# The up projection of the last layer with seven half-size block products per pair in place of eight

## The edit

The first four pairs are computed as before. For the other 18 pairs the two tiles and the activations are treated as a 2 x 2 block product: channels in two halves, gate and up columns, tokens in two halves of 256. It is formed from seven block products of half size in place of eight (Winograd's variant of Strassen's algorithm). The operands a11, a12, a22 are parts of the weight tiles, s1 to s4 sums and differences of such parts, t1 to t4 those of the activations. The activations are multiplied by gain and `inv` first (`xs`), and the t operands are formed and split once. Weight sums are made by VectorE for each pair; the high parts of the seven operands by ScalarE, the low parts by VectorE, where GpSimd made them. GpSimd goes on with the low parts at the down projection. VectorE adds the products up out of PSUM. A pair uses four banks. The gated results of all pairs are kept in `acts`, and their high and low parts are made at the down projection, in a ring of eight.

```diff
+FRONT = 4
+PLAN = "N" * FRONT + "S" * 18
+NAMES = {"S": ("a11", "s3", "s2", "s1", "a12", "a22", "s4"), "N": ("g0", "g1", "u0", "u1")}
+OPERANDS = [(p, name) for p in range(FRONT, FC) for name in NAMES[PLAN[p]]]
+OPERAND = {o: i for i, o in enumerate(OPERANDS)}
+SEVENS = [p for p in range(FC) if PLAN[p] == "S"]
+SUMS = ("s3", "s1", "s2", "s4")
+SLOTS = 12
+MAIN_SLOTS = 8
+COMBINED = 7
...
-        ffn_xg_hi, ffn_xg_lo = (place(104 + 16 * i, f"ffn_xg_{i}", [P, DC, S], f32r) for i in range(2))
+        ffn_xg_hi, ffn_xg_lo = (place(28 + 16 * i, f"ffn_xg_{i}", [P, DC, S], f32r) for i in range(2))
...
+        acts = place(16, "acts", [P, FC, S])
+        front_gated = place(24, "front_gated", [P, 2, S])
+        xs = place(60, "xs", [P, DC, S])
+        xs_hi, xs_lo = (place(76 + 16 * i, f"xs_{i}", [P, DC, S], f32r) for i in range(2))
+        t_hi, t_lo = (place(108 + 16 * i, f"t_{i}", [P, len(T_NAMES), DC // 2, S // 2], f32r) for i in range(2))
...
+        act_hi, act_lo = (place(108 + 16 * i, f"act_{i}", [P, ACT_RING, S], f32r) for i in range(2))
...
+            for p in range(FRONT, FC):
+                for i in range(RAW):
+                    if p == FRONT:
+                        sp.wait_ge(tile_lo, max(t for t in range(FIRST_OPERAND) if t % RAW == i) + 1)
+                    elif p == FRONT + 1:
+                        sp.wait_ge(norm["ffn"].xg_lo, norm["ffn"].chunks + 2 * DC)
+                    else:
+                        sp.wait_ge(tile_lo, pair_count(p - 2))
+                    landed = odd_loaded[i] if (p - FRONT) % 2 else tile_loaded[i]
+                    sp.dma_start(pair_raw(p, i), stream[TILE["ffn_up"] + 2 * p + i]).then_inc(landed, 16)
...
-            low_tiles(N_TILES, first=TILE["mix"] + 24)
+            low_tiles(FIRST_OPERAND, first=TILE["mix"] + 24)
+            pool.wait_ge(tile_lo, DOWN)
+            for d in range(FC):
+                pool.wait_ge(tile_hi, DOWN + d + 1)
+                s = DOWN_SLOT[d % RING]
+                pool.tensor_tensor(w_lo[:, s, 0:D], raw[:, d % RAW, 0:D], plain(w_hi[:, s, 0:D]),
+                                   ALU.subtract).then_inc(tile_lo, 1)
...
+            def t_high(i):
+                act.wait_ge(n.x_ready, 2 * DC + i + 1)
+                source = xs[:, CHUNKS[(0, 0, 1, 1)[i]], TOKENS[(0, 1, 1, 0)[i]]]
+                act.activation(t_hi[:, i], source, ACT.Copy).then_inc(n.xg_hi, 1)
...
+            def operand_high(p, name):
+                wait_loaded(act, p, int(name in ("s1", "a22", "u0", "u1")))
+                if name in SUMS:
+                    act.wait_ge(summed, sum_count(p, name))
+                freed = slot_freed(OPERAND[p, name])
+                if freed:
+                    act.wait_ge(tile_used, freed)
+                else:
+                    act.wait_ge(n.summed, DC - 1)
+                act.activation(operand(p, name)[0], operand_raw(p, name), ACT.Copy).then_inc(tile_hi, 1)
...
+            def copy_p1(p):
+                i = SEVENS.index(p)
+                if i:
+                    act.wait_ge(combined, COMBINED * i)
+                act.wait_ge(tile_used, operand_count(p, "a11"))
+                act.activation(p1_copy[:], pair_banks(p)[0][:, TOKENS[0]], ACT.Copy).then_inc(copied, 1)
...
+            def act_high(d):
+                act.wait_ge(act_ready, d + 1)
+                act.wait_ge(tile_used, operand_count(SEVENS[-1], "s4") if d < ACT_RING else DOWN + d - ACT_RING + 1)
+                act.activation(act_hi[:, d % ACT_RING, :], acts[:, d, :], ACT.Copy).then_inc(act_hi_done, 1)
...
+            for p in range(FRONT, FC):
+                if p > FRONT:
+                    silu(p - 1)
+                if PLAN[p] == "S":
+                    copy_p1(p)
+                if p + 1 < FC:
+                    for name in NAMES[PLAN[p + 1]][1:]:
+                        operand_high(p + 1, name)
+                if p + 2 < FC:
+                    operand_high(p + 2, NAMES[PLAN[p + 2]][0])
+            down_split(0)
+            act_high(0)
+            down_split(1)
+            act_high(1)
+            silu(FC - 1)
+            down_split(2)
+            act_high(2)
+            for d in range(AHEAD, FC):
+                down_split(d)
+                act_high(d)
...
-                dve.wait_ge(tile_used, turn * RING + (TILE["ffn_up"] + j + 1))
-                n = j // 2
-                if j % 2 == 0:
-                    dve.tensor_tensor(gated[:, n % 2, :], bank[j % 4][:], inv[:], ALU.mult).then_inc(ffn_evac, 1)
...
+            def front_evacuate(p):
+                for i, target in enumerate((front_gated[:, p % 2, :], acts[:, p, :])):
+                    dve.wait_ge(tile_used, TILE["ffn_up"] + 2 * p + i + 1)
+                    dve.tensor_tensor(target, bank[(2 * p + i) % 4][:], inv[:], ALU.mult).then_inc(ffn_evac, 1)
+            def front_gate(p):
+                dve.wait_ge(ffn_evac, 2 * p + 2)
+                dve.wait_ge(gate_silu, p + 1)
+                dve.tensor_tensor(acts[:, p, :], acts[:, p, :], front_gated[:, p % 2, :], ALU.mult).then_inc(act_ready, 1)
+            def scaled(k):
+                dve.scalar_tensor_tensor(xs[:, k, :], x[:, k, :], col("ffn_norm", k), inv[:], ALU.mult, ALU.mult).then_inc(n.x_ready, 1)
+            def scaled_low(i):
+                c = slice(2 * i, 2 * i + 2)
+                dve.wait_ge(n.xg_hi, n.chunks + DC + i + 1)
+                dve.tensor_tensor(xs_lo[:, c, :], xs[:, c, :], plain(xs_hi[:, c, :]), ALU.subtract).then_inc(n.xg_lo, 1)
+            b11, b12, b21, b22 = (xs[:, c, t] for c in CHUNKS for t in TOKENS)
+            def t_low(i):
+                dve.wait_ge(n.xg_hi, n.chunks + DC + DC // 2 + i + 1)
+                dve.tensor_tensor(t_lo[:, i], (b11, b12, b22, b21)[i], plain(t_hi[:, i]), ALU.subtract).then_inc(n.xg_lo, 1)
+            def low(p, name):
+                dve.wait_ge(tile_hi, operand_count(p, name))
+                hi, lo = operand(p, name)
+                dve.tensor_tensor(lo, operand_raw(p, name), plain(hi), ALU.subtract).then_inc(tile_lo, 1)
+            def sum_3_1(p):
+                wait_loaded(dve, p, 0)
+                wait_loaded(dve, p, 1)
+                dve.tensor_tensor(s3_sum[:], pair_raw(p, 0, 0), pair_raw(p, 1, 0), ALU.subtract).then_inc(summed, 1)
+                dve.wait_ge(summed, sum_count(p, "s3"))
+                dve.tensor_tensor(pair_raw(p, 1, 0), pair_raw(p, 1, 0), pair_raw(p, 1, 1), ALU.add).then_inc(summed, 1)
+            def sum_2(p):
+                dve.wait_ge(tile_lo, operand_count(p, "a11"))
+                dve.wait_ge(summed, sum_count(p, "s1"))
+                dve.tensor_tensor(pair_raw(p, 0, 0), pair_raw(p, 1, 0), pair_raw(p, 0, 0), ALU.subtract).then_inc(summed, 1)
+            def sum_4(p):
+                dve.wait_ge(tile_lo, operand_count(p, "a12"))
+                dve.wait_ge(summed, sum_count(p, "s2"))
+                dve.tensor_tensor(pair_raw(p, 0, 1), pair_raw(p, 0, 1), pair_raw(p, 0, 0), ALU.subtract).then_inc(summed, 1)
+            def finish(p):
+                dve.wait_ge(gate_silu, p + 1)
+                up = acts[:, p, :] if PLAN[p] == "S" else pair_banks(p)[1][:]
+                dve.tensor_tensor(acts[:, p, :], up, gated[:, p % 2, :], ALU.mult).then_inc(act_ready, 1)
+            def combine(p, name, target, product, other):
+                dve.wait_ge(tile_used, operand_count(p, name))
+                dve.tensor_tensor(target, product, other, ALU.add).then_inc(combined, 1)
+            def combine_u(p):
+                banks, done = pair_banks(p), COMBINED * SEVENS.index(p)
+                dve.wait_ge(copied, COPIED_BEFORE + SEVENS.index(p) + 1)
+                combine(p, "s2", u2_sum[:], banks[0][:, TOKENS[1]], p1_copy[:])
+                dve.wait_ge(combined, done + 1)
+                combine(p, "s3", u3_sum, banks[1][:, TOKENS[0]], u2_sum[:])
+            def combine_v(p):
+                banks, done = pair_banks(p), COMBINED * SEVENS.index(p)
+                combine(p, "s1", v_sum, banks[2][:, TOKENS[0]], u2_sum[:])
+                dve.wait_ge(combined, done + 3)
+                combine(p, "s3", acts[:, p, TOKENS[1]], banks[1][:, TOKENS[0]], v_sum)
+                combine(p, "a12", gated[:, p % 2, TOKENS[0]], banks[3][:, TOKENS[0]], p1_copy[:])
+            def combine_up(p):
+                combine(p, "a22", acts[:, p, TOKENS[0]], pair_banks(p)[1][:, TOKENS[1]], u3_sum)
+            def combine_gate(p):
+                combine(p, "s4", gated[:, p % 2, TOKENS[1]], pair_banks(p)[2][:, TOKENS[1]], v_sum)
+            front_evacuate(0)
+            for c in range(DC):
+                scaled(c)
+            front_gate(0)
+            for i in range(DC // 2):
+                scaled_low(i)
+            front_evacuate(1)
+            dve.wait_ge(n.xg_lo, n.chunks + DC + DC // 2)
+            dve.wait_ge(n.x_ready, 2 * DC)
+            dve.tensor_tensor(b11, b12, b11, ALU.subtract).then_inc(n.x_ready, 1)
```

(219 more changed lines are left out.)

64 lines of the change are left out of this document (38 added, 26 removed).

## What the kernel has to compute

```
xn = rms_norm(x, ffn_norm_g[l])
gate, up = jnp.split(xn @ w_gate_up[l], 2, axis=-1)
x = x + (jax.nn.silu(gate) * up) @ w_down[l]
return rms_norm(x, final_norm_g)
```

## The kernel as it stood

| | before |
|---|---|
| time, median of 3 runs | 1330.09 us (1329.92 to 1331.34) |
| profiled execution, time / span | 1329.39 us / 1327.6 us |
| busy in the span: PE, VectorE, ScalarE, GpSimd | 1315.6, 641.2, 540.5, 548.6 us |
| chain that ended last | PE 95% |
| busy in the 100 us from 1000 to 1100 us (inside the up projection): PE, PE weight load, VectorE, ScalarE, GpSimd | 100.00, 80.47, 23.49, 28.45, 45.34 us |
| granted TensorE clock in that stretch | 1.00 |

### One profiled run, no edit

The page is one execution under the profiler, slowest core; times in us unless marked ns, Lnnn a source line. Parts: engine busy times, 40 slices in busy tenths (PEclk is TensorE's granted clock), DMA queues, the critical chain, the costliest instruction groups (busy, mean ns, idle before and its releaser), DMA issues.

```text
span 1327.6 us, 16670 instructions
## 1 busy us (share of the span) xinstructions
PE 1315.6 (99%) x6166; PEld 1076.6 (81%) x6166; DVE 641.2 (48%) x1021; ACT 540.5 (41%) x904; POOL 548.6 (41%) x246
## 2 busy tenths in 40 slices
PE   8999999999999999999999999999999999999998
PEld 7888888888778888888888888897788888888886
DVE  7998728233382366665524655577842222220002
ACT  5223323223242565666633345676442222222112
POOL 2455444444444443343444342343354444443441
PEclk9999999999999999999999999999999999999999
DMA  4223322223622422325333363434232222222221
GB/s 160 96 95 119 111 93 98 95 94 136 230 84 75 143 80 64 96 64 191 116 107 96 98 192 109 126 112 145 80 110 89 90 93 92 95 95 95 94 89 72
DMA packets 43244, 143.33 MB, mean 108 GB/s; under 512 B 6032, under 2 KB 6032, under 8 KB 42416
## 3 DMA queue, kind: packets, MB, share of 16 engines
q1 hardware_dynamic: 39376, 129.88, 30.2%
q10 hardware_dynamic: 3808, 12.64, 2.6%
HBM read 121.46 MB, written 10.49 MB: 99 GB/s over the span
## 4 chain that ended last, share of the span: by engine, by line
PE 95%; DVE 2%; ACT 2%; DMA 1%; issue 0%; POOL 0%; SPq 0%; DVEq 0%; ACTq 0%
PE bank L1514 30%; PE bank L1516 30%; PE bank L1515 30%; PE bank L1684 2%; PE bank L1673 1%; PE bank L1674 1%; PE bank L1538 1%; DMA x<-x_in 0%; DVE pool_sqsum L983 0%; ACT w_hi L563 0%; ACT pool_xg L589 0%; PE bank L1829 0%; PE bank L1830 0%; DVE zv L1384 0%; PE bank L1971 0%
## 5 line engine op out<-in xcount | busy, mean ns | idle before, releaser
L501 POOL TENSOR_TENSOR w_lo<-raw,w_hi 128x1024 fp32r<-128x1024 f32 x206 | 507.9, 2468 | 737.1 <-ACT w_hi L563 737.1
L563 ACT ACTIVATE w_hi<-raw 128x1024 fp32r<-128x1024 f32 (+1 forms) x207 | 217.4, 1054 | 371.4 <-PE bank L1516 317.2
L1514 PE MATMUL bank<-ffn_xg,w_hi 128*128 128x512 f32 x352 | 139.5, 396 | 0.0
L1515 PE MATMUL bank<-ffn_xg,w_hi 128*128 128x512 f32 x352 | 139.3, 396 | 0.0
L1516 PE MATMUL bank<-ffn_xg,w_lo 128*128 128x512 f32 x352 | 139.2, 395 | 0.0
L1514 PE MATMUL bank<-y_hi,w_hi 128*128 128x512 f32 x256 | 101.5, 396 | 0.0
L1515 PE MATMUL bank<-y_lo,w_hi 128*128 128x512 f32 x256 | 101.2, 396 | 0.0
L1516 PE MATMUL bank<-y_hi,w_lo 128*128 128x512 f32 x256 | 101.2, 395 | 0.0
L1514 PE MATMUL bank<-pool_xg,w_hi 128*128 128x512 f32 x248 | 98.4, 397 | 0.0
L1515 PE MATMUL bank<-pool_xg,w_hi 128*128 128x512 f32 x248 | 98.1, 396 | 0.0
L1516 PE MATMUL bank<-pool_xg,w_lo 128*128 128x512 f32 x248 | 98.1, 395 | 0.0
(11 more groups left out here) (353 smaller groups left out, 2827.4 us busy)
## 6 DMA issues: line engine op xcount, KB each, us to landing
raw<-stream SPq DMA_DIRECT2D x205, 512.0 KB, 3.3
spill<-x ACTq DMA_DIRECT2D x2, 2048.0 KB, 7.4
xg_spill<-mla_xg ACTq DMA_DIRECT2D x2, 2048.0 KB, 11.9
rope_q<-turned_hl SPq DMA_DIRECT2D x64, 64.0 KB, 2.1
zx<-xg_spill SPq DMA_DIRECT2D x2, 1536.0 KB, 9.4
stacked<-fq SPq DMA_DIRECT2D x24, 128.0 KB
stacked<-fk SPq DMA_DIRECT2D x24, 128.0 KB
x<-x_in SPq DMA_DIRECT2D x4, 512.0 KB, 6.8
```

Of the source, the lines that this page charges most:

```text
L501: pool.tensor_tensor(w_lo[:, j % RING, 0:width], raw[:, j % RAW, 0:width], plain(w_hi[:, j % RING, 0:width]), ALU.subtract).then_inc(tile_ ...
L563: act.activation(w_hi[:, t % RING, 0:width], raw[:, t % RAW, 0:width], ACT.Copy).then_inc(tile_hi, 1)
L1514: pe.matmul(target, a_hi, b_hi, start=start, stop=False)
L1515: pe.matmul(target, a_hi, b_lo, start=False, stop=False)
```

## On the chip

The edit hardly moved the run time (+0.46%).

The changed kernel takes 1336.33 us (1335.55 to 1336.98, 5 runs), the kernel before 1329.94 us in the same session (5 runs): ratio 1.0046, 95% interval 1.0034 to 1.0057. It is slower by about 6 us, where 5 us of gain were forecast.

What follows compares the result with a forecast made beforehand. TensorE set the stage's time before; VectorE was to become the limit by a little. 11 us won in 18 pairs, less 4 at the start and 2 before the down projection, saves 5: 1325 us, range 1313 to 1338.

Steps and rivals of the forecast that it cites:

- The changed pairs: 18 later up-projection pairs: TensorE 10.1 us per pair, VectorE the limit by a little at 10.3 to 10.8; 11 us saved.
- The start: End of the front pairs, 993 us: VectorE's activation work and first pair's weights are not done; 4 us charged.
- The forecast's own way to a slower kernel: VectorE's round takes 11.3 us, the start stalls TensorE by 8 us: 1340 us; chance of slower 0.28.
- How the terms were added: Whole kernel: 11 us won in 18 pairs minus 6 us at the ends, 5 us saved.
- The step to the down projection: Before the down projection, the first high and low parts wait for the last product; 2 us charged.

## Review

### Why the prediction was wrong

The forecast was 1325 us, 5 us faster, from three terms: 11 us won in the 18 changed pairs, 4 us lost at their start, 2 us lost ahead of the down projection. Measured were 1336.33 us, 6 us slower.

- **The changed pairs: right in size.** The forecast was that TensorE's 84 matmuls of 256 columns start 0.12 us apart, that VectorE, given the low parts and the sums, is the limit by a little with a round of 10.3 to 10.8 us, and that 11 us are won. The matmuls start 0.12 us apart, the round is 10.54 us, the 18 pairs take 190.4 us in place of 201.7: 11.3 us. One part of the round was not forecast: VectorE waits 0.24 us in it for TensorE.
- **The start: the step that failed.** The forecast charged 4 us, for VectorE not being done with the activations and the first operands when TensorE ends the four front pairs. The first changed pair started 14.2 us late, at 1007.8 us in place of 993.6. 11.6 us of that TensorE stood waiting for the seventh front tile, a tile that the change leaves as it was; then its clock was at 0.50 (1.2 GHz), after it had stood still, which cost about 2.3 us more. ScalarE made that tile's high part at 982.13 us (974.01 before), queued behind the scaled activations and a silu; and GpSimd's low part took 10.81 us in place of 2.40. The forecast knew that GpSimd and VectorE hold each other up, but only as VectorE's loss, one operation of 2.85 us in place of 0.68. Here it went the other way: VectorE ran without a gap, and GpSimd's low part ended only 2.3 us after VectorE had turned to an operation that reads PSUM. With one added wait, in which VectorE stood still, GpSimd's low parts of the seventh and eighth tile took 4.68 us in place of 13.58. (The forecast's own way to a slower kernel, a stall of 8 us at the start and a round of 11.3 us, came true by half: the stall was larger, the round was not.)
- **How the terms were added: wrong as well.** The forecast made VectorE the limit of the pairs, but then added the start as a wait of TensorE that is paid once. Where VectorE is the limit, what counts is when VectorE begins its rounds. It reached its first weight sum 35.5 us after the root of the norm, and the down projection started 199.4 us after that. With ScalarE's two high parts put earlier TensorE began the changed pairs 8.9 us sooner and the kernel was only 4.3 us faster (1332.07 us); with the last two front low parts made by VectorE, and no wait of TensorE for GpSimd left, it took 1331.33 us, no faster than before the change. With the high parts early the 18 pairs took 194.7 us, so that 7.0 us were won and not 11.3. In all these runs, and in the one with the added wait, the distance from first weight sum to down projection was 198.6 to 199.9 us.
- **The step to the down projection:** 2 us forecast, 3.2 measured. The forecast's reason, the first high and low parts behind the last product, took 1.7 us. The rest lies in the projection, most of it a wait of 1.2 us for the last gated result, which was not forecast: VectorE's operations ahead of it and for it took 2.47 and 2.86 us in place of 0.69 while GpSimd worked.

The main cause of the slower kernel is thus VectorE's chain of work from the moment the norm's root is there: scaling, splitting and combining the activations, then 18 rounds of 10.5 us. It takes 234.9 us to the start of the down projection, where TensorE's work from the same moment on had taken 230.3 before: 4.6 us are lost there and 1.5 us in the down projection. About 4 us of the 4.6 come from the last two front tiles: GpSimd released their raw buffers late, and VectorE stood idle for 5.94 us. ScalarE's late high parts and GpSimd's hold-up make that up together. With the high parts early, and the hold-up still there (11.27 us for two low parts), the chain was 230.6 us; with these low parts made by VectorE it was 231.0 us. Even so nothing is won: the chain is then as long as TensorE's work was. What shows that VectorE's chain is the cause: with VectorE's first weight sum 35.5 us after the root (the changed kernel) or 34.7 (the added wait) the kernel took 1336.33 and 1335.53 us, with 32.0 (high parts early) or 31.1 (VectorE makes two low parts) 1332.07 and 1331.33 us. In these three runs TensorE began the changed pairs 4.3, 8.9 and 8.7 us sooner than in the changed kernel, and only 0.8, 4.3 and 5.0 us of that reached the time. And with six front pairs in place of four, two rounds fewer for VectorE and its front work under TensorE's, the kernel took 1324.51 us, 0.9955 of before (0.9939 to 0.9972). In that kernel VectorE also made six of the front's low parts, and ScalarE's order was changed. Not tried was the same with GpSimd keeping these low parts, so how the gain splits between the two rounds and the time won for the front work stays open.

### What to carry to other kernels

When a change takes work from the limiting engine and gives some to another, follow the other engine as a chain from the moment its input exists: its preparation and its rounds add up on it, and an early start of the first engine was little help here. An engine that becomes full can also hold up one that works beside it, as VectorE did GpSimd, so look for tiles that the change does not touch but whose helpers now queue behind new work. How many units stay with the old method is then a size to balance: six pairs did better here than four, and no other number was tried.

### What was not expected of the hardware

- A GpSimd subtraction of 128 x 1024, 2.40 us alone, took 10.81 us while VectorE ran operations with two SBUF inputs back to back, and ended 2.3 us after the first VectorE operation that read PSUM. In the down projection, where VectorE comes second, it is VectorE's that is long: 2.48 us, ending just after GpSimd's, for a subtraction that takes 0.68 us alone. It is so in 20 of the 22 such subtractions there. From 1206 us on it cost nothing, as TensorE did not wait for it; at the start of the down projection TensorE waited 1.2 us behind it.

```profile
1217.52 2.41 POOL L663 TENSOR_TENSOR w_lo<-raw,w_hi 128x1024 fp32r<-128x1024 f32 x1 [3.19 <-ACT w_hi L1090]
1217.99 2.48 DVE L1841 TENSOR_TENSOR act<-acts,act 128x512 fp32r<-128x512 f32 x1 [3.12 <-ACT act L1096]
```

- After a wait of 11.6 us TensorE's granted clock was 0.50 (990 to 995 us), and from 1000 us on it was 1.00. Shorter waits were followed by a lower clock too: 0.55 from 1005 to 1010 us, after waits of 4.0 and 3.0 us, where VectorE made the last two front low parts.
